# Copying q by residue before the scores of a dilated attention stage

**Profiler page.** The page is one execution under the profiler, slowest core; times in us unless marked ns, Lnnn a source line. Parts: engine busy times, 40 slices in busy tenths (PEclk is TensorE's granted clock), DMA queues, the critical chain, the costliest instruction groups (busy, mean ns, idle before and its releaser), DMA issues.

```text
span 2561.5 us, 47491 instructions; the slowest of 8 cores (2550.0 to 2561.5 us)
## 1 busy us (share of the span) xinstructions
PE 2324.4 (91%) x13424; PEld 956.1 (37%) x13424; DVE 1940.4 (76%) x2854; ACT 1955.5 (76%) x2721; POOL 375.5 (15%) x355
## 2 busy tenths in 40 slices
PE   5888599999757889999899879998999999999999
PEld 2444244454412333333333323333333333333444
DVE  4888475865878778987988888889878887888432
ACT  5656477677667779799889887988899889899262
POOL 3567321222500000000000000000000000000010
PEclk9989799999758999999999999999999999999999
DMA  8851223324323976356426542654365366356483
GB/s 200 199 138 50 89 88 116 103 93 105 108 85 120 171 156 128 123 128 128 113 94 126 128 95 89 126 123 121 97 120 102 120 150 118 89 115 105 142 140 83
DMA packets 142586, 302.58 MB, mean 118 GB/s; under 512 B 32640, under 2 KB 71680, under 8 KB 140288
## 3 DMA queue, kind: packets, MB, share of 16 engines
q0 software_dynamic: 34432, 104.35, 25.4%
q1 hardware_dynamic: 107904, 195.21, 23.9%
HBM read 336.73 MB, written 67.11 MB: 158 GB/s over the span
## 4 chain that ended last, share of the span: by engine, by line
PE 70%; DVE 8%; DMA 7%; issue 7%; ACT 5%; POOL 2%; DVEq 0%; POOLq 0%; SPq 0%; another core or an unknown queue 0%; ACTq 0%
PE pb L1020 20%; PE pb L1034 12%; PE pb L597 6%; PE pb L945 6%; PE pb L974 5%; PE pb L960 4%; PE pb L958 4%; PE pb L575 3%; PE pb L998 3%; PE pb L541 2%; DMA oa<-osb 2%; POOL t L399 1%; DMA W<-w_in 1%; PE pb L248 1%; PE pb L544 1%
## 5 line engine op out<-in xcount | busy, mean ns | idle before, releaser
L1020 PE MATMUL pb<-h2T,ring 128*128 128x512 bf16 x2816 | 678.7, 382 | 13.7 <-DMA ring<-wgu 8.7
L1066 ACT ACTIVATE E<-pb 128x1024 bf16<-128x1024 f32 (+1 forms) x576 | 562.1, 976 | 109.1 <-PE pb L945 93.1
L1020 PEld LDWEIGHTS pb<-h2T,ring 128*128 128x128 bf16 x2816 | 253.2, 98 | 356.0 <-issue 98.4
L1180 DVE TENSOR_TENSOR E<-E,X 128x2048 bf16<-128x2048 bf16 x256 | 312.8, 1222 | 55.3 <-ACT X L1077 53.5
L1077 ACT ACTIVATE X<-pb 128x1024 bf16<-128x1024 f32 (+1 forms) x288 | 281.4, 977 | 86.4 <-PE pb L960 80.2
L696 POOL DMA_DIRECT2D ring<-wgu x176 | 93.3, 530 | 1708.7 <-PE pb L1020 1696.5
L1034 PE MATMUL pb<-Wd,actT 128*128 128x512 bf16 x1408 | 334.5, 381 | 6.8 <-DVE actT L1229 6.8
L1071 ACT ACTIVATE sp<-sp 128x1024 bf16<-128x1024 bf16 (+1 forms) x288 | 291.1, 1014 | 6.2 <-DVE sp L1170 5.4
L945 PE MATMUL pb<-q,kv 64*128 64x512 bf16 (+1 forms) x1152 | 225.3, 386 | 44.7 <-ACT E L1066 31.2
L1143 DVE TENSOR_SCALAR E<-E 128x2048 bf16<-128x2048 bf16 (+1 forms) x288 | 190.1, 660 | 53.8 <-ACT E L1066 53.3
L643 ACT ACTIVATE P<-pb 128x1024 bf16<-128x1024 f32 (+1 forms) x192 | 173.1, 934 | 72.7 <-PE pb L575 57.0
(11 more groups left out here) (97 smaller groups left out, 3280.4 us busy)
## 6 DMA issues: line engine op xcount, KB each, us to landing
ring<-wgu POOLq DMA_DIRECT2D x176, 512.0 KB, 5.6
kv<-kv SPq DMA_DIRECT2D x144, 256.0 KB, 3.1
xs<-x SPq DMA_DIRECT2D x32, 512.0 KB, 6.9
xr<-x SPq DMA_DIRECT2D x32, 512.0 KB, 4.3
x<-xr SPq DMA_DIRECT2D x32, 512.0 KB, 3.0
xy<-x SPq DMA_DIRECT2D x32, 512.0 KB, 3.7
out<-xy SPq DMA_DIRECT2D x32, 512.0 KB, 2.9
hT_d<-hT SPq DMA_DIRECT2D x8, 1024.0 KB, 5.9
```

Source lines behind the costliest of these rows:

```text
L1020: m = e.matmul(K.banks[MIX.bank[(kind, n)]], lhsT=K.ring[n % 3][:, c, sl(1 if up else 0, 128)], rhs=K.h2T[t % 2][:, c, :], start=(c == 0), ...
L1066: e.activation(out=K.E[i % 4][:, par, :, seen(i)], in_=K.pb[0][:].rearrange("p (h t) -> p h t", h=2)[:, :, seen(i)], func=AF.Exp).then_inc ...
L1180: a = e.tensor_tensor(out=ei[:].rearrange("p r h t -> p r (h t)"), in0=ei[:].rearrange("p r h t -> p r (h t)"), in1=K.X[n % 2][:].rearrang ...
```

**Old kernel.**

- median of 3 runs: 2563.25 us (2562.27 to 2827.85)
- profiled execution, its time / its span: 2563.05 us / 2561.5 us
- TensorE busy over the span: 2324.4 us (91%)
- VectorE, ScalarE, GpSimd busy: 1940.4 (76%), 1955.5 (76%), 375.5 us (15%)
- share of the score products (L575) in the chain of waits that ended last: 3%
- share of TensorE in that chain: 70%
- longest wait in the dilated stage put down to the score products: ScalarE's exponential: 57.0 us in 49 waits

**Task.**

```python
DILATED_PAIRS = ((128, 1), (512, 4), (2048, 16))      # (window, dilation)
h = rmsnorm(x); proj = h @ w_in
qa = rope(rmsnorm(heads(proj[..., 0:512])));  ka = rope(rmsnorm(heads(proj[..., 512:1024])))
for window, r in DILATED_PAIRS:                        # 8 heads of 64, 4096 tokens
    # tokens regrouped by residue mod r; query i of a residue attends keys i-128..i of it
    s = einsum('bhrnqd,bhrnkd->bhrnqk', qb, with_prev(kb)) * 64 ** -0.5
    p = exp(s - max(s)) masked;  o = p @ v;  den = sum(p)
# the three branches are merged by their softmax denominators
...   # eight more heads with stick-breaking attention; output projection; SwiGLU
```

**Modification.** For pairs 1 to 3 ScalarE writes a copy of q with the tokens of each residue side by side, in four pieces of 1024 elements a partition, for dilation 16 (`q16`) and dilation 4 (`q4`); for pair 0 only for dilation 4: 28 copies. The score products of these units read the copy as their moving operand; the keys are read from `qkT` with the stride as before. The scores wait for their piece, and a piece is overwritten when the last scores that read it in the pair before have been issued and done. The copies are a new stream of ScalarE, last in its list. A semaphore `s_qs` and the two tiles are new.

```diff
@@ -443,6 +443,22 @@
 CROSS = [u for u, a in enumerate(UNITS) if not a["last"]]
 PAIR_UNITS = len(UNITS) // 4
 
+PIECES = [(p, r, k) for p in range(4) for r in (16, 4) for k in range(4) if p or r == 4]
+PIECE_OF = {a: n for n, a in enumerate(PIECES)}
+
+
+def piece_of(u):
+
+    a = UNITS[u]
+    return PIECE_OF.get((a["p"], a["r"], a["c"] * 4 // a["r"]))
+
+
+def piece_free(n):
+
+    p, r, k = PIECES[n]
+    return max((u for u, a in enumerate(UNITS) if (a["p"], a["r"], a["c"] * 4 // a["r"]) == (p - 1, r, k)), default=-1)
+
+
 
 def unit_width(u):
     return 384 if UNITS[u]["last"] else 512
@@ -468,7 +484,7 @@
 
 
 def dil_streams():
-    S, PV, vs, ex, mk, a_ev, d_ev, a_rec, d_div, a_out, d_out = ([] for _ in range(11))
+    S, PV, vs, ex, mk, a_ev, d_ev, a_rec, d_div, a_out, d_out, qs = ([] for _ in range(12))
     mp = []
     vl, od, hl, ko, so, pf, ring, ws = ([] for _ in range(8))
     for p in range(4):
@@ -478,7 +494,8 @@
         f = unit_width(u) / 512
         k = (16, 4, 1).index(a["r"])
         p = a["p"]
-        S.append((("S", u), 0.3, [("ex", u - 2)]))
+        n = piece_of(u)
+        S.append((("S", u), 0.3, [("ex", u - 2), ("qs", -1 if n is None else n)]))
         ex.append((("ex", u), 0.08 + 0.9 * f, [("S", u), through(u - 4)]))
         if u % 4 == 3:
             mp.append((("mp", u), 0.1 + 2.0 * f, [("ex", u)]))
@@ -498,6 +515,8 @@
                 a_rec.append((("de", n), 0.6, [("dl", n)]))
                 d_div.append((("om", n), 0.7, [("de", n), ("od", n - 2)]))
                 od.append((("od", n), 2.5, [("om", n)]))
+    for n, (p, r, k) in enumerate(PIECES):
+        qs.append((("qs", n), 0.95, [("S", piece_free(n) if (p - 1, r, k) in PIECE_OF else -1)]))
     for G in range(8):
         hl.append((("hl", G), 6.0, [("vs", 12 * (G - 1) - 1)]))
         for n in range(12):
@@ -518,7 +537,7 @@
         pf.append((("pf", 1 + c), 6.0, early[:1] + [("ws", c - 2)]))
         ws.append((("ws", c), 3.1, [("pf", 1 + c)]))
     ring.append((("rg", 0), 2.0, early[:1]))
-    return {"PE": [PV, S, vs], "ACT": [a_ev, a_rec, a_out, ex], "DVE": [d_ev, d_div, d_out, mk], "POOL": [ring, mp, ws],
+    return {"PE": [PV, S, vs], "ACT": [a_ev, a_rec, a_out, ex, qs], "DVE": [d_ev, d_div, d_out, mk], "POOL": [ring, mp, ws],
             "SP": [vl, od, hl, ko, so, pf]}
 
 
@@ -568,13 +587,20 @@
         p, r, c, kb = a["p"], a["r"], a["c"], a["kb"]
         if u >= 2:
             e.wait_ge(K.s_ex, u - 1)
+        piece = piece_of(u)
+        if piece is not None:
+            e.wait_ge(K.s_qs, piece + 1)
         for j in range(2):
             n = 128 if a["last"] and j else 256
             ks = (kb + j) * 128 * r + c
+            qs = c * (S // r) + (kb + j) * 128
             for h in range(2):
+                if piece is None:
+                    q = K.qkT[sl(h, 64), p, 0, ks:ks + (n - 1) * r + 1:r]
+                else:
+                    q = (K.q16 if r == 16 else K.q4)[sl(h, 64), qs:qs + n]
                 m = e.matmul(K.pb[u % 2][:, h * 512 + j * 256:h * 512 + j * 256 + n],
-                             lhsT=K.qkT[sl(h, 64), p, 1, ks:ks + 127 * r + 1:r],
-                             rhs=K.qkT[sl(h, 64), p, 0, ks:ks + (n - 1) * r + 1:r], start=True, stop=True)
+                             lhsT=K.qkT[sl(h, 64), p, 1, ks:ks + 127 * r + 1:r], rhs=q, start=True, stop=True)
         m.then_inc(K.s_sc, 1)
 
     def project(m):
@@ -642,6 +668,14 @@
                 e.wait_ge(K.s_pv if was == "PV" else K.s_px, i + 1)
             e.activation(out=K.P[n % 4][:, :, 0:w], in_=K.pb[n % 2][:].rearrange("p (h t) -> p h t", h=2)[:, :, 0:w],
                          func=AF.Exp).then_inc(K.s_ex, 1)
+        elif kind == "qs":
+            p, r, k = PIECES[n]
+            if (p - 1, r, k) in PIECE_OF:
+                e.wait_ge(K.s_sc, piece_free(n) + 1)
+            m = r // 4
+            e.activation(out=(K.q16 if r == 16 else K.q4)[:, sl(k, 1024)].rearrange("x (c n) -> x c n", c=m),
+                         in_=K.qkT[:, p, 0, :].rearrange("x (n c) -> x c n", c=r)[:, sl(k, m), :],
+                         func=AF.Copy).then_inc(K.s_qs, 1)
         elif kind == "cp":
             u = CPS[n]
             e.wait_ge(K.s_pv, u + 1)
@@ -1404,6 +1438,7 @@
         K.rden = sbs(t, "rden", 2, [128, 512], F32)
         K.odt = sbs(t, "odt", 2, [128, 512], BF16)
         K.ones = sb(t, "ones", [128, 64], BF16)
+        K.q16, K.q4 = (sb(t, n, [128, S], BF16) for n in ("q16", "q4"))
     att.close()
     with ExitStack() as t:
```

More of the change, by code:

```diff
@@ L24 @@
         "s_vs s_vc s_ident "
-        "s_ones s_sc s_ex s_mk_ s_mp s_pv s_px s_vsb s_oa_ s_ob s_cp s_ad s_dl s_de s_om "
+        "s_ones s_qs s_sc s_ex s_mk_ s_mp s_pv s_px s_vsb s_oa_ s_ob s_cp s_ad s_dl s_de s_om "
         "s_z s_E s_cl s_mk s_u1 s_F s_G s_L s_C s_X s_A s_O s_oc "
```

**Estimate beforehand.** TensorE was taken to bound the dilated stage: 36 us saved, about 30 with strided keys, of which 10 to 12 and 8 are kept; copies give some 3 back, net about 16. Forecast 2547 us, range 2530 to 2562.

**After the run.** The edit hardly moved the run time (-0.33%).

The changed kernel took 2556.69 us (median of 12 runs) beside 2566.78 us for the kernel before in the same comparisons: ratio 0.9967, 95% interval 0.9954 to 0.9979. That is 8.5 us of the 2563 of the record above, faster by more than the measurement is uncertain and within 2%. The profiled execution has a span of 2554.5 us on its slowest core.

The account below looks back on a forecast made before the run.

Parts of the forecast that it names:

- TensorE bounds the stage and saves 36 us, about 30 with the strided keys: Dilated stage: contiguous q saves TensorE 22 us in dilation 16 and 14 in dilation 4; strided keys may keep some 6.
- ScalarE and VectorE let only 18 to 20 us through: Dilated stage: ScalarE's room keeps 10 to 12 of 22 us in dilation 16, VectorE's 8 of 14 in dilation 4.
- A copy takes 1 to 2 us, 28 to 56 in all: ScalarE in the dilated stage: 28 added copies of 1024 elements, estimated from evictions of 1.02 and 1.07 us.
- some 3 us back: Dilated stage: copies in front of an exponential in ScalarE's fixed order give back some 3 us of the gain.
- Eight copies run free at the start: Start of the dilated stage: eight copies fit while ScalarE is idle for ten microseconds as the first transfers land.
- The stages behind it shift unchanged: Stages after the dilated one: they move with its end and are otherwise unchanged; no size of their own.
- the strongest way to the other side: Dilated stage: 20 strided copies of 2 us, each before an exponential TensorE waits for, cost 40 us against 30 saved: 2575 us.

**Why the prediction missed.**

It forecast 2547 us, a gain of 16; measured were 2556.69 us and a ratio of 0.9967, a gain of 8.5 (0.33% of 2563 us). The main cause: 28 copies put 44.1 us of new work on ScalarE, in a stage where ScalarE is nearly full in dilation 16 as soon as the score products are quicker, and where an exponential that comes late holds up VectorE. With the reads of q contiguous and no copies made (the scores then read wrong tokens), the kernel reached a ratio of 0.9897 in the order of before; with the copies added and that order kept, 0.9987. The copies cost 21.6 us of a possible 24.7. The new order that came with the copies is a second cause and overlaps the first: without copies it costs 16.3 us, and in it the copies cost 6.9.

- **TensorE bounds the stage and saves 36 us, about 30 with the strided keys.** Right, and the 36 better than the 30: the score products went from 111.4 to 76.6 us, 34.8 less, and with no copies made 37.4 less. Strided keys kept next to nothing: a unit of dilation 4 fell to 0.32 us, the price of dilation 1 (0.335), one of dilation 16 to 0.36.
- **ScalarE and VectorE let only 18 to 20 us through, 10 to 12 of them in dilation 16 and 8 in dilation 4.** The mechanism was right and the size low: 24.7 us reached the stage's last product when no copy was made, with ScalarE 10.00 of 10 busy in the middle of dilation 16. Counted at the end of every sixteenth exponential, 16.0 us came from dilation 16 and 8.5 from dilation 4.
- **A copy takes 1 to 2 us, 28 to 56 in all.** Held in the sum: 1.15 us with dilation 4, 2.1 to 2.3 with dilation 16, 44.1 in all.
- **The copies give "some 3 us back".** This is the step that failed: it measured 21.6 us in the order of before. The forecast took most copies to fit into the dilation 4 slices and put a small sum, with no working, on those ahead of an exponential. Where they stand decides. With only the 16 copies for dilation 4 made (18.2 us of work), they cost 7.0 us; the first twelve did fit, at 1.4 us together, and the last four cost 6.1, since each makes the next exponential late and VectorE, which masks it, waits 0.9 to 1.1 us. The 12 for dilation 16 (25.9 us of work) added 14.6. With all copies 14.4 us of the loss are in pair 2, where four copies stand in dilation 16: they last 8.5 us, ScalarE had 2.7 of 31.2 us free there, and the stretch is 6.3 us longer.
- **Eight copies run free at the start.** Five did, before 301 us; the other three came in pair 0's dilation 16, 2.1 us each, in slices where ScalarE was 9.32 to 10.00 of 10 busy.
- **"The stages behind it shift unchanged", and the order was not spoken of.** This left out a term. The copies entered the model that fixes the order of every engine, and all orders changed. Without copies the new order costs 16.3 us at the last product (385.2 against 401.5): projections moved ahead make the early pairs longer, pair 0 by 8.5 us, and pair 3, with fewer of them left, is no shorter. With copies the two orders are within 1.6 us of each other. But the new order issues the last load of w_out ahead of the last four output transfers, and the gap before the next stage fell from 11.8 to 5.9 us. The kernel before with the loads of w_out and their scaling left out has 5.8 us there and a ratio of 0.9975. So 5.9 of the 7.4 us by which the next stage starts sooner, most of the measured gain, is a side effect of the order.

The sum in marks of the stage is then: reads -24.7, copies +21.6, order +1.6, gap -5.9, together -7.4 us. With the order first and the copies second the middle terms are +16.3 and +6.9, and the sum is the same. The measured 8.5 lies within the comparison's uncertainty of it (5.4 to 11.8 us). That the time came out inside the stated range of 2530 to 2562 us owes something to luck: the loss to the copies was seven times the 3 us allowed for, and 5.9 us of the gain came from a term that the forecast did not have. Two slips did not matter: VectorE in the slice of dilation 16 was given as 2.46 where the row says 2.66, and 2563 plus 40 less 30 is 2573, not 2575. That last sum, the strongest way to the other side, named the mechanism that took the gain, with each side too large: 21.6 against 24.7.

What stays open: whether a better place for the copies exists in an order made for them, and what makes copies and order overlap as they do. Neither was tested.

**What to carry to other kernels.**

When a change takes work from the fullest engine and gives some to the next, subtract the saving first and then ask how much room the next engine has; here it had little left, and half of the copies' length (21.6 of 44.1 us) came back as time. Ask too what waits for the step behind the new one: four copies of 1.15 us, each just ahead of an exponential that a busy engine needs next, cost 6.1 us, and twelve of the same length elsewhere 1.4. Where a program fixes its order by a model, a new step reorders everything: give the step a length of zero in the model and measure with and without the work in both orders. The effects need not add: here the work cost 21.6 us in one order and 6.9 in the other. Look at what stands last in each queue before a stop of all engines; one load in the wrong place was worth 6 us, and all the rest of this change 1.5.

**What the runs showed of the hardware.**

TensorE's reading of a strided bf16 operand was slower already at a stride of 4 elements: 0.55 us for the four products of a unit against 0.32 with a contiguous copy and the keys strided as before, and 0.80 against 0.36 at a stride of 16. The Trainium skill, page "SBUF — State Buffer", section "Door 1: The DMA port swizzle", says that bf16 can be strided by up to 8 elements for free and pays beyond; the trace of stride 16 agrees, that of stride 4 does not for TensorE, and for ScalarE nearly does: its copy of 1024 elements took 1.15 us with a read stride of 4 (contiguous evictions of that size, which read the matmul results, took 1.02) and 2.1 to 2.3 us with 16. Keys loaded with a stride beside a contiguous q left a unit within 0.03 us of the price of dilation 1.
